# Layer 1's convolution, last product, second norm and scores in two sets of tiles, (0,1) and (2,3,4), instead of three

## What was changed

The three pairs become two sets, (0,1) and (2,3,4). Set (2,3,4) is convolved in job 5 and finished in job 6; tile 4 has no part of its own in jobs 7 and 8 any more. Each diagonal or weight tile in jobs 5 and 6 is now multiplied with three tiles (384 columns) instead of two, and tile 4's dot-product operand, scores, squares and queries lie in buffers that are dead by then. One row load of the prologue is issued later, because its place changes.

```diff
-    PAIRS = ((0, 1), (2, 3), (4,))
-    CONV_SLOT = (3, 5, 7)
-    POST_SLOT = (4, 6, 8)
-    pair = lambda i: i // 2
+    SETS = ((0, 1), (2, 3, 4))
+    CONV_SLOT = (3, 5)
+    POST_SLOT = (4, 6)
+    set_of = lambda i: int(i >= 2)
...
-    conv_tick = lambda p: (70, 72, 58)[p]
+    conv_tick = lambda p: (70, 72)[p]
-    later = lambda p, e: (12, 4, 0)[p] * e
-    query_tick = lambda p, b: (72 + 3 * b, 66 + 3 * b, 60 + 7 * b // 2)[p]
-    ahead = lambda p: (12, 14, 14)[p]
+    later = lambda p, e: (12, 4)[p] * e
+    query_tick = lambda p, b: (72 + 3 * b, 70 + 3 * b)[p]
+    ahead = lambda p: (12, 14)[p]
...
-        qT1 = sb("qT1", [P, 2, 2 * P], 102400)
+        qT1, qT_late, sd_late = sb("qT1", [P, 2, 2 * P], 102400), sb("qT_late", [P, 2, 3 * P], 148992), sb("sd_late", [P, 3 * P], 152064)
+        h_late, s_late, sq_late = sb("h_late", [P, 2, D], 132608), sb("s_late", [P, PH, 2, P], 140800), sb("sq_late", [P, 3, KD, P], 0)
...
-        cv = sb("pair", [P, 2, KD, P], 155008)
+        cv = sb("set", [P, 3, KD, P], 155008)
...
+        own_banks = lambda e: (2, 3, 1)[e]
+
+        def score_cols(p, b, e):
+            if p == 0:
+                return banks[:, 6 + b % 2, (2 + e) * P:(3 + e) * P]
+            return banks[:, 4 + b % 2, e * P:(e + 1) * P]
...
             @block.sync
...
+                        if b == 4:
+                            sp.wait_ge(S["head_scaled"], NCC + NT - 1)
+                            load_row(sp, K, gate0[1], 1, 0, 2, rows_in[1])
...
                         if b == 1:
...
-                            load_row(sp, K, gate0[1], 1, 0, 2, rows_in[1])
...
                         for e in range(E):
                             for a in range(2):
-                                last = nc.tensor.matmul(ps[:, 2 + e, a * 512:(a + 1) * 512], cv[:, e, k, :],
+                                last = nc.tensor.matmul(ps[:, own_banks(e), a * 512:(a + 1) * 512], cv[:, e, k, :],
                                                         wq[:, n % 2].rearrange("p k c -> p (k c)")[:, a * 512:(a + 1) * 512], start=(k == 0), stop=(k == KD - 1))
```

More of the change, by code:

```diff
@@ L1409, in phase_trunk @@
     glu_tick = lambda g, b: (20, 22)[g] + 6 * b
-    conv_tick = lambda p: (70, 72, 58)[p]
+    conv_tick = lambda p: (70, 72)[p]
     glu_base = lambda i: 12 if i in (1, 4) else 4
-    later = lambda p, e: (12, 4, 0)[p] * e
-    query_tick = lambda p, b: (72 + 3 * b, 66 + 3 * b, 60 + 7 * b // 2)[p]
-    ahead = lambda p: (12, 14, 14)[p]
+    later = lambda p, e: (12, 4)[p] * e
+    query_tick = lambda p, b: (72 + 3 * b, 70 + 3 * b)[p]
+    ahead = lambda p: (12, 14)[p]
     glu_col = lambda i: 0 if i == 0 else T_CTX + 2 * PADC + (i - 1) * P
-    units_in = lambda p: KD * (1, 2, 2)[p]
-    place_of = lambda j: j - 2 if j < NT else (0, 1, 0, 2, 1)[j - NT]
+    units_in = lambda p: KD * (1, 2)[p]
+    h_place = lambda j: (1, 2, 0)[j - 2] if j < NT else (1, 2, 1)[j - NT]
+    score_place = lambda j: j - 2 if j < NT else (0, 1, 0, 2)[j - NT]
     with ExitStack() as mem:
@@ L1443, in phase_trunk @@
         glu = sb("glu", [P, KD, CPAD], 132608)
-        cv = sb("pair", [P, 2, KD, P], 155008)
+        assert CONV_SLOT[-1] < POST_SLOT[-1]
+        cv = sb("set", [P, 3, KD, P], 155008)
         both = cv[:].rearrange("p t k c -> p k t c")
@@ L1453, in phase_trunk @@
         sub = cands[:, 1, :].rearrange("p (a n) -> p a n", a=2)
-        gate0 = [ring[:, 2, 0:D], hring[:, NT - 3, :]]
+        gate0 = [ring[:, 2, 0:D], hring[:, h_place(NT - 1), :]]
         nrows = [ring[:, 3, :].rearrange("p (a d) -> p a d", a=2), nrows1]
@@ L1457, in phase_trunk @@
         members_of = lambda g: (trio[:].rearrange("p t k c -> p k t c"), both)[g]
+        squares_of = lambda p: (sq, sq_late)[p]
+        queries_of = lambda p: (qT1, qT_late)[p]
+        deviations = lambda p: (sd, sd_late)[p][:, 0:len(SETS[p]) * P]
+        own_banks = lambda e: (2, 3, 1)[e]
[3 more added lines that the diff above has]
+            return banks[:, 4 + b % 2, e * P:(e + 1) * P]
         ps = mem.enter_context(nc.psum_tensor("t_ps", [P, 4, D], F32))
@@ L1484, in h_of @@
                 return (h_context, h_latent)[j][:]
-            return hring[:, place_of(j), :]
+            if j >= NT + 3:
+                return h_late[:, j - NT - 3, :]
+            return hring[:, h_place(j), :]
         def scores_of(j):
@@ L1489, in scores_of @@
                 return (s_context, s_latent)[j]
-            return sring[:, place_of(j)]
+            return s_late if j == NT + 4 else sring[:, score_place(j)]
         at_slot = lambda s: [i for i in range(NT) if NORM_SLOT[i] == s]
-        pairs_at = lambda slots, s: [p for p in range(len(PAIRS)) if slots[p] == s]
+        pairs_at = lambda slots, s: [p for p in range(len(SETS)) if slots[p] == s]
         pairs_by = lambda slots, s: sum(at <= s for at in slots)
-        mixed_by = lambda s: sum(POST_SLOT[pair(i)] <= s for i in range(NT))
+        mixed_by = lambda s: sum(POST_SLOT[set_of(i)] <= s for i in range(NT))
         def windows(p, b, w):
[L1499 to L1504, removed]
+            a, step = glu_col(SETS[p][0]) + w, glu_col(SETS[p][1]) - glu_col(SETS[p][0])
+            E = len(SETS[p])
+            return glu[:, b, a:a + E * step].rearrange("p (t c) -> p t c", t=E)[:, :, 0:P]
+        tiles_of = lambda ap, p: ap[:, 0:len(SETS[p]) * P].rearrange("p (t c) -> p t c", c=P)
         groups_at = lambda s: [g for g in range(len(GROUPS)) if GLU_SLOT[g] == s]
@@ L1511, in phase_trunk @@
             for p in pairs_at(POST_SLOT, s):
-                for i in PAIRS[p]:
+                for i in SETS[p]:
                     NORMS["keys", i] = NT + len(NORMS)
@@ L1694, in select @@
                     scored = S["cs_copied"] if j == 0 else S["ls_copied"] if j < NT else S["s_copied"]
-                    dve.wait_ge(scored, (NC * pair(j - NT) if j >= NT else 0) + 2 * (hd + 1))
+                    dve.wait_ge(scored, (NC * set_of(j - NT) if j >= NT else 0) + 2 * (hd + 1))
                     own(*(V.max(top[:, a, 0:8], s[a]) for a in range(2)))
@@ L1835, in taps @@
                         for m, b in enumerate(range(NPE, KD)):
-                            src, dst = windows(p, b, w), cv[:, 0:len(PAIRS[p]), b, :]
+                            src, dst = windows(p, b, w), cv[:, 0:len(SETS[p]), b, :]
                             if w == 0:
@@ L1846, in centre @@
                 def centre(p):
-                    E = len(PAIRS[p])
+                    E = len(SETS[p])
                     each = lambda ap: tiles_of(ap, p).unsqueeze(2).to_broadcast([P, E, KD, P])
@@ L1853, in centre @@
                     dve.wait_ge(S["sd_root"], p + 1)
-                    m = own(V.reciprocal(sd[:, 0:E * P], sd[:, 0:E * P]))
+                    m = own(V.reciprocal(deviations(p), deviations(p)))
                     yield 17
                     after_own(m)
-                    V.tensor_tensor(cv[:, 0:E], cv[:, 0:E], each(sd), ALU.mult).then_inc(S["scaled1"], 1)
+                    V.tensor_tensor(cv[:, 0:E], cv[:, 0:E], each(deviations(p)), ALU.mult).then_inc(S["scaled1"], 1)
                 def mix(p, e):
-                    i = PAIRS[p][e]
+                    i = SETS[p][e]
                     yield 41 + later(p, e)
@@ L1863, in mix @@
                     dve.wait_ge(S["lrow_in"], 16 * (7 if i else 4))
-                    m = own(V.tensor_tensor(y, ps[:, 2 + e, :], lrow[:, 3, :], ALU.add))
+                    m = own(V.tensor_tensor(y, ps[:, own_banks(e), :], lrow[:, 3, :], ALU.add))
                     yield 42 + later(p, e)
@@ L1929, in _ @@
                     for p in pairs_at(POST_SLOT, s):
-                        for e in range(len(PAIRS[p])):
+                        for e in range(len(SETS[p])):
                             sides += [Side(mix(p, e)), Side(norm_two(p, e))]
@@ L2034, in blocks @@
                         bias = VEC["cv_b_dw"] + b
-                        nc.scalar.activation(cv[:, 0:len(PAIRS[p]), b, :], tiles_of(banks[:, 4 + b % 2, :], p), ACT.Identity,
+                        nc.scalar.activation(cv[:, 0:len(SETS[p]), b, :], tiles_of(banks[:, 4 + b % 2, :], p), ACT.Identity,
                                              bias=K.vec[:, bias:bias + 1]).then_inc(S["block_out"], 1)
                 def post(p):
-                    members = PAIRS[p]
+                    members = SETS[p]
                     E = len(members)
@@ L2043, in post @@
                     act.wait_ge(S["summed"], POST_SLOT[p])
-                    nc.scalar.activation(sq[:, 0:E], cv[:, 0:E], ACT.Square).then_inc(S["squared"], 1)
+                    nc.scalar.activation(squares_of(p)[:, 0:E], cv[:, 0:E], ACT.Square).then_inc(S["squared"], 1)
                     yield 14
                     act.wait_ge(S["var_done"], p + 1)
-                    nc.scalar.activation(sd[:, 0:E * P], banks[:, 7, 0:E * P], ACT.Sqrt, bias=K.gneps[:, 1:2]).then_inc(S["sd_root"], 1)
```

(13 more changed lines are left out.)

## The program it belongs to

```python
def mixer_odd(h, w_pw1, b_pw1, w_dw, b_dw, ln_g, ln_b, w_pw2, b_pw2):
    u = h @ w_pw1 + b_pw1
    u = u[..., :D_CONV] * jax.nn.sigmoid(u[..., D_CONV:])
    u = depthwise_conv(u, w_dw) + b_dw          # 31 taps, 1024 channels
    u = jax.nn.silu(layernorm(u, ln_g, ln_b, LN_EPS))
    return u @ w_pw2 + b_pw2

def peer(h, w_q, keys, u_tab, v_tab):           # for each block of 128 tokens
    q = (xb @ w_q).reshape(BLOCK, PEER_HEADS, D_QUERY)
    s1, s2 = ...                                # q halves against keys[0], keys[1]
    ...                                         # top 16 of each, top 16 of their sums, for 8 heads
    act = gelu(einsum('thkd,td->thk', u_tab[eidx], xb))
    return einsum('thk,thkd->td', g * act, v_tab[eidx])

# layer 1
hp = modulate(rmsnorm(xp, norm_g[1, 0]), sp1, cp1);  xp = xp + gp1 * mixer_odd(hp, ...)
hp = modulate(rmsnorm(xp, norm_g[1, 1]), sp2, cp2);  xp = xp + gp2 * peer(hp, ...)
# the same for the latents xs
```

## Where the time went without the edit

| | |
|---|---|
| time, median of 3 | 4156.71 us (4153.82 to 4158.24) |
| the profiled execution's own time | 4163.27 us |
| its span in the trace | 4161.4 us |
| busy: TensorE / VectorE / ScalarE / GpSimd | 3015.8 / 2756.2 / 1578.1 / 1497.4 us |
| mean granted TensorE clock | 0.886 of full speed |
| HBM read | 1500.17 MB |

### Profiler output for the unedited kernel

One profiled execution on the slowest core, in us unless ns is written; L12 is line 12 of the kernel. 1 busy time (PEld: TensorE's weight loads), 2 busy tenths in 40 slices (PEclk: granted clock), 3 DMA queues, 4 the chain that ended last, 5 costly groups with the idle time before them and its releaser, 6 DMA issues.

```text
span 4161.4 us, 67278 instructions
## 1 busy us (share of the span) xinstructions
PE 3015.8 (72%) x24700; PEld 1452.0 (35%) x24700; DVE 2756.2 (66%) x6942; ACT 1578.1 (38%) x4895; POOL 1497.4 (36%) x1307
## 2 busy tenths in 40 slices
PE   8998888978775555599865868887685576565555
PEld 5646775433221111144421524442241241132111
DVE  2756556776666676667867566787656787656764
ACT  3534222433332332345533334553432463322332
POOL 0000000444344444444544434454444444443443
PEclk9999999999997777799988979998897898998877
DMA  4165004999999999999999999999999999999998
GB/s 168 44 245 231 7 4 186 413 420 420 418 411 420 412 414 421 417 417 415 414 385 391 419 420 418 418 419 407 403 419 421 420 419 413 418 419 419 412 421 333
DMA packets 228422, 1507.65 MB, mean 362 GB/s; under 512 B 31086, under 2 KB 32073, under 8 KB 57601
## 3 DMA queue, kind: packets, MB, share of 16 engines
q0 software_dynamic: 185216, 1343.99, 78.2%
q1 hardware_dynamic: 42440, 159.26, 9.8%
q10 hardware_dynamic: 442, 0.12, 0.0%
HBM read 1500.17 MB, written 3.10 MB: 361 GB/s over the span
## 4 chain that ended last, share of the span: by engine, by line
DMA 44%; PE 20%; DVE 8%; ACT 5%; issue 3%; POOL 3%; SPq 0%; PEldq 0%; POOLq 0%; ACTq 0%; DVEq 0%
DMA t_ring<-in_peer_uv,t_eidx 42%; PE t_ps L2451 10%; DVE t_ring L1779 6%; POOL t_ring L1641 3%; PE t_ps L2329 2%; PE t_ps L2348 2%; ACT t_dg L1970 1%; DMA t_wq<-in_cv_w_pw 1%; PE t_ps L2407 1%; ACT t_wgt L1964 1%; PE t_ps L2193 1%; PE t_ps L2377 1%; ACT t_wgt L1959 1%; PE t_ps L2249 1%; PE t_ps L2452 1%
## 5 line engine op out<-in xcount | busy, mean ns | idle before, releaser
L1641 POOL DMA_INDIRECT t_ring<-in_peer_uv,t_eidx x1280 | 1484.7, 1160 | 2282.0 <-PE t_ps L2454 1773.7
L2451 PE MATMUL t_ps<-t_ring,t_dg 64*64 64x512 f32 x2560 | 1536.5, 731 | 1016.5 <-ACT t_dg L1970 984.2
L1779 DVE SCALAR_TENSOR_TENSOR t_ring<-t_ring,t_hring 128x1024 f32<-128x1024 f32 x1024 | 1255.8, 1227 | 768.2 <-DMA t_ring<-in_peer_uv,t_eidx 765.4
L2454 PE MATMUL t_ps<-t_ring,t_dg 64*64 64x512 f32 x2560 | 1553.5, 738 | 0.0
L2453 PE MATMUL t_ps<-t_ring,t_dg 64*64 64x512 f32 x2560 | 1553.2, 738 | 0.0
L2452 PE MATMUL t_ps<-t_ring,t_dg 64*64 64x512 f32 x2560 | 1553.0, 738 | 0.0
L2451 PEld LDWEIGHTS t_ps<-t_ring,t_dg 64*64 64x64 f32 x2560 | 341.3, 154 | 1996.2 <-issue 1967.9
L1959 ACT ACTIVATE t_wgt<-t_dots 128x2 f32<-128x2 f32 x640 | 130.2, 204 | 1908.2 <-DVE t_ring L1779 1907.3
L1970 ACT ACTIVATE t_dg<-t_eye,t_wgt 128x64 f32<-128x64 f32 x1280 | 376.7, 340 | 2.1 <-ACT t_wgt L1964 1.1
L2453 PEld LDWEIGHTS t_ps<-t_ring,t_dg 64*64 64x64 f32 x2560 | 342.3, 154 | 0.0
L2454 PEld LDWEIGHTS t_ps<-t_ring,t_dg 64*64 64x64 f32 x2560 | 342.0, 154 | 0.0
(11 more groups left out here) (390 smaller groups left out, 4431.5 us busy)
## 6 DMA issues: line engine op xcount, KB each, us to landing
ev_mod_place<-in_mod_w SPq DMA_DIRECT2D x40, 1024.0 KB, 9.5
t_wq<-in_peer_w_q SPq DMA_DIRECT2D x62, 512.0 KB, 7.9
t_ring<-in_peer_uv,t_eidx POOLq DMA_INDIRECT x1280, 13.6
t_wg<-in_cv_w_pw SPq DMA_DIRECT2D x32, 512.0 KB, 7.9
t_wq<-in_cv_w_pw SPq DMA_DIRECT2D x24, 512.0 KB, 8.3
fr_wring<-in_ab_w_in SPq DMA_DIRECT2D x21, 512.0 KB, 3.5
ev_mod_ring<-in_mod_w SPq DMA_DIRECT2D x8, 1024.0 KB, 18.6
t_wg<-in_peer_w_q SPq DMA_DIRECT2D x16, 512.0 KB, 7.9
```

The costliest lines, as they stand in the source:

```text
L1641: pool.indirect_dma_start(ring[:, place[n], :], None, table, bass.IndirectOffsetOnAxis(ap=eidx[:, s % 2, r:r + 1], axis=0)).then_inc(row_i ...
L1779: V.scalar_tensor_tensor(ring[:, place[n], 0:D], ring[:, place[n], 0:D], 1.0, h_of(j), ALU.mult, ALU.mult, accum_out=dots[:, j % 2, r:r + ...
L2451: nc.tensor.matmul(straight[low], diagonal[low], row[low, 0:512], **ends)
L2454: nc.tensor.matmul(crossed[low], diagonal[high], row[high, 512:D], **ends).then_inc(S["used"], 1)
```

## Timing with the edit

The edit hardly moved the run time (+0.13%).

| | before | after |
|---|---|---|
| median of 20 runs | 4155.66 us (4151.76 to 4159.05) | 4161.54 us (4156.96 to 4168.09) |
| ratio after / before | | 1.0013, 95% interval 1.0008 to 1.0019 |
| the profiled execution's span | 4161.4 us | 4165.6 us |
| HBM read | 1500.17 MB | 1487.59 MB |

A forecast was written before the change was run, and what follows sets the result against it. The prediction took the gathers (DMA) to bound the stretch. It summed -30 (bytes) + 14 (taps) + 4 (queries) + 5 (last product) + 2 (waits) = -5 us, so 4152 us, 8 in 10 between 4134 and 4176.

The forecast's parts named there:

- The bytes: Tile 4's own pass over the weights: 24 loads of 512 KB, 12.6 MB, dropped; 30 us gained at 417 GB/s.
- TensorE as the limit of the tap stretch: Job 5's convolution taps over three tiles: 152 us of TensorE against about 131 us of DMA, 14 us lost.
- the ring of eight gathered rows: Buffer of gathered rows: rows already in flight still land, so of 20 us too many in the taps 14 are lost.
- VectorE just under the limit: Tap stretch: VectorE, busy 110.78 of 130 us, gets some 13 us more work and stays just under.
- the step that failed: Job 6's losses as forecast: 5 us for the last product, 4 us for the queries, 2 us for waits.
- 5 us for the last product: Job 6, last product over three tiles: TensorE passes the DMA by about 7 us over 16 rows, 5 lost.
- 4 us for the queries: Job 6, query stretch: about 145 + 5 us of TensorE against 141 us of DMA, 4 lost after the ring.
- 2 us for waits: Two small waits of the fuller jobs 5 and 6, 2 us lost.
- The rival named: Tap stretch: TensorE reaches only 0.93 busy, taps lose 30 us, kernel 4172 us; no own chance, slower in all 0.29.

## Afterwards

### Why the prediction was right on the gain and wrong on the balance

The forecast was 4152 us, 4 to 5 us faster than before; measured were 4161.54 against 4155.66 us, a ratio of 1.0013 (1.0008 to 1.0019), so 6 us slower. The time lies inside the forecast range of 4134 to 4176 and the change is within 0.2%, which the forecast gave 0.33, but its sign is the other.

The forecast was a difference of 5 us between terms of up to 30 us, so 3 us more in the taps and 11 us more in job 6 were enough to turn its sign.

**The main cause.** The work that moved cost more than the bytes saved. A job is the gather loop of one tile in one layer, with 128 picks (ticks). Jobs 7 and 8 got 31 us shorter (2.7 and 28.4), most of it the time of 12.6 MB of weights in a stretch that the gathers bind. Jobs 5 and 6, which now also carry the third tile, got 40 us longer: 17.6 in job 5, all of it in the stretch of the convolution taps, where TensorE had been busy 0.90 of the time, and 22.3 in job 6, with the last product, the second norm and the queries. With TensorE's taps alone cut back to two tiles the kernel with the change took 4147.81 us, 14 us less; with them alone widened to three in the kernel before, 4176.37 against 4160.55 us.

**The bytes: right.** The forecast was 24 loads of 512 KB at 417 GB/s, 30 us. Job 8 fell from 351.4 to 323.0 us, and the kernel before without just these loads took 4129.12 against 4160.55 us.

**TensorE as the limit of the tap stretch: right mechanism, too small.** The forecast priced a three-tile tap at 0.66 us; it took 0.680. It gave the 155 taps 152 us of TensorE against 131 us of DMA, 20 us too many, and let the ring of eight gathered rows take back 6 of them, so 14 lost; 17.6 us were lost. Two errors partly cancelled in this, so that the 14 owes something to luck. The first is a count: 53 rows are those of a window of 130 us that holds 139 taps, while the 155 taps stand beside 56. With 56 rows the forecast's own prices, 0.66 us for a tap and 0.97 for a row, give 157 us of TensorE. 156.6 were measured, with 0.68 and 0.92 in place of the two, against 141.1 us that the stretch took before: an excess of 15.5 us and not 20. The second is what the ring gives back, for which there was no row: none of the 15.5 us came back, and the stretch took 158.7 us. The price of the width agrees with a rule. 128 more columns added 0.680 - 0.468 = 0.212 us to a tap, at a granted clock of 0.97 to 1.00. The Trainium skill, "FP8 and Floating Point Precision", section "TensorE Precision Notes", says that true FP32 goes through the array in four passes; an estimate from that, four times 128 columns at 2.4 GHz, is 0.213 us, and the trace agrees.

**VectorE just under the limit: right.** The forecast gave VectorE 13 us more work in the tap stretch and held that it would not bind there; it got 12.1 (121.20 to 133.26 us). Leaving tile 4 out of all but the first of VectorE's taps changed nothing (4162.1 us). Only with TensorE relieved does a remainder of some 3 us show that is likely VectorE's.

**Job 6: the step that failed.** The forecast took 5 us for the last product, 4 us for the queries and 2 us for waits, 11 in all; the job took 22.3 us more. Two of its terms were wrong: the waits, at 2 us, and the third tile's residual add and second norm, which had no term at all.

The product was forecast to cost 5 us in the 16 ticks in which it is made. TensorE was full in these ticks, 24 to 39 (50.3 of 50.3 us), yet these ticks grew by 1 us only. The cost came later, as a wait. VectorE works in order, and the tick of its residual add, 41, was left where it stood for two tiles. TensorE, with 48 products instead of 32, ended later, and VectorE stood still for 10.6 us ahead of all later dot products, so that ring places came free later. Ticks 40 to 47 took 37.7 instead of 27.6 us, 10.1 us for the product and its wait together, where 7 were forecast for the product and all waits. Moving that add and what follows by 4 ticks, with all work kept, brought the kernel to 4156.53 us, level with before, and job 6 to 373.9 from 382.4 us. Leaving out the third tile's product instead gave about the same, 4155.47 us.

The norms came out at 7.1 us: ticks 48 to 63 took 44.5 instead of 37.4 us. The forecast looked at VectorE in the tap stretch only. Here VectorE, with three residual adds and norms instead of two, was busy 37.8 us (31.8 before) and waited 6.5 us for ScalarE's part of them, which fills the 44.5 us, while DMA fell from 371 to 284 GB/s. Without the third tile's product these ticks still took 44.5 us.

The queries were about right: 4 us forecast, and 4.8 us in all ticks from 64 on. While the query products run, TensorE is busy 140.0 of 145.9 us (114.7 of 136.3 before), and DMA is at 405 GB/s instead of 419.

**What stays open in job 6.** That the norms cost 7 us and the queries some 5 is read from the traces; neither was taken away by a run of its own. With the product for two tiles job 6 still took 373.3 against 360.1 us before.

**The rival named.** The forecast's strongest way to the slower side was that TensorE reaches only 0.93 busy and the taps lose 30 us. It did not happen: TensorE was 0.99 busy (156.62 of 158.70 us). The kernel got slower by another way, the wait for the product and the third norm in job 6.

### What to carry to other kernels

Bytes saved in one stage are only kept if the work that moves finds room in the stage where it goes. Work out each stage's load on every engine after the move, stages of a few ticks and their waits included, and count the gathers in the same window as the work beside them. Where one engine's load passes the other's, take the larger whole: here 156.6 us of TensorE beside 141.1 us of gathers made 158.7 us, with nothing off for a buffer of eight rows. In a kernel whose side work runs at fixed ticks, look at every consumer of a widened product: moving it by 4 ticks of 128, and with it a wait of 10.6 us, was the difference between 6 us of loss and a tie.

### What the runs showed of the hardware

By the profile's records, in which the ends of products are modelled, TensorE can be busy almost without a gap: 157.11 of 157.40 us, with 64x64 quadrant products of the picks and 384-column taps interleaved, at a granted clock of 0.99. Before, the same stretch was 0.90 busy (126.60 of 141.10 us) and not the limit.

The Trainium skill, "Perfetto Trace Analysis", section "Identifying the Most-Contended Engine", advises to judge TensorE's headroom by its share of weight loads and by the arithmetic done, since pipelined products mislead. Here the share of weight loads went the wrong way: 72.90 of 141.10 us (0.52) while the gathers were the limit, 72.49 of 158.70 us (0.46) when TensorE was, since each load now served 384 columns instead of 256. The arithmetic done, the other measure, went the right way (155 taps of 384 instead of 256 columns), and so did the busy time of products, taken as a union of their records: 0.90, then 0.99.

The mean granted clock was high where TensorE had much to do, 0.97 and 1.00 in the tap stretch before and after. It was lower, 0.78 instead of 0.85 in job 7 and 0.76 instead of 0.88 in job 8, once TensorE had only the picks there. Those jobs were no slower for it, with DMA at 421 and 418 GB/s.
